# Sliding-window attention units inside a stream of matrix products: each unit's transposition moved one step nearer to its softmax

**Profile.** One profiled execution on the slowest core, in us unless ns is written; L12 is line 12 of the kernel. 1 busy time (PEld: TensorE's weight loads), 2 busy tenths in 40 slices (PEclk: granted clock), 3 DMA queues, 4 the chain that ended last, 5 costly groups with the idle time before them and its releaser, 6 DMA issues. The chain is left out here.

```text
span 2559.6 us, 33468 instructions
## 1 busy us (share of the span) xinstructions
PE 2445.6 (96%) x12473; PEld 1953.8 (76%) x12473; DVE 1262.8 (49%) x2342; ACT 952.4 (37%) x1490; POOL 1228.7 (48%) x1594
## 2 busy tenths in 40 slices
PE   7999999999999999999999999998888998999998
PEld 5787777888888778876788878877565667788887
DVE  6983653442335668356343243356688844512211
ACT  5333442432322533344232232254336755523321
POOL 3443435555556635353555555565333332555543
PEclk9999999999999999999999999999988999999999
DMA  4232222333322332222233322223210011223222
GB/s 156 83 88 66 87 63 86 105 110 99 99 99 85 104 85 77 81 83 62 88 107 119 100 87 99 93 97 108 90 55 7 2 34 42 96 94 101 96 98 83
DMA packets 80289, 218.60 MB, mean 85 GB/s; under 512 B 15744, under 2 KB 25344, under 8 KB 79616
## 3 DMA queue, kind: packets, MB, share of 16 engines
q1 hardware_dynamic: 60912, 200.96, 24.3%
q10 hardware_dynamic: 19216, 15.51, 2.2%
HBM read 207.78 MB, written 2.10 MB: 82 GB/s over the span
## 5 line engine op out<-in xcount | busy, mean ns | idle before, releaser
L906 POOL TENSOR_TENSOR w_lo<-w_raw,w_hi 128x256 fp32r<-128x256 f32 (+1 forms) x1482 | 1157.7, 811 | 1202.3 <-ACT w_hi L1471 1202.2
L967 PE MATMUL psG<-h_hi,w_hi 128*128 128x512 f32 x1880 | 752.2, 400 | 12.6 <-POOL h_lo L913 3.5
L968 PE MATMUL psG<-h_lo,w_hi 128*128 128x512 f32 x1880 | 736.7, 392 | 0.0
L969 PE MATMUL psG<-h_hi,w_lo 128*128 128x512 f32 x1880 | 735.9, 391 | 0.0
L1471 ACT ACTIVATE w_hi<-w_raw 128x1024 fp32r<-128x1024 f32 (+4 forms) x417 | 404.0, 969 | 501.4 <-PE psG L969 485.3
L967 PEld LDWEIGHTS psG<-h_hi,w_hi 128*128 128x128 f32 x1880 | 356.0, 189 | 105.3 <-issue 17.7
L969 PEld LDWEIGHTS psG<-h_hi,w_lo 128*128 128x128 f32 x1880 | 355.5, 189 | 75.4
L968 PEld LDWEIGHTS psG<-h_lo,w_hi 128*128 128x128 f32 x1880 | 356.0, 189 | 73.1 <-issue 2.7
L967 PE MATMUL psG<-m_hi,w_hi 128*128 128x512 f32 x800 | 311.9, 390 | 1.1 <-DVE m_lo L1951 1.1
L969 PE MATMUL psG<-m_hi,w_lo 128*128 128x512 f32 x800 | 311.5, 389 | 0.0
L968 PE MATMUL psG<-m_lo,w_hi 128*128 128x512 f32 x800 | 311.4, 389 | 0.0
(11 more groups left out here) (356 smaller groups left out, 2718.7 us busy)
## 6 DMA issues: line engine op xcount, KB each, us to landing
w_raw<-wstream SPq DMA_DIRECT2D x327, 512.0 KB, 3.3
w_raw<-wstream SPq DMA_DIRECT2D x64, 256.0 KB, 2.6
w_raw<-wstream SPq DMA_DIRECT2D x16, 384.0 KB, 3.0
work_b<-work_b ACTq DMA_DIRECT2D x16, 256.0 KB, 3.7
work_b<-cmpw ACTq DMA_DIRECT2D x2, 2048.0 KB, 8.2
x<-xT SPq DMA_DIRECT2D x4, 512.0 KB, 7.9
small_work<-ssmp ACTq DMA_DIRECT2D x8, 256.0 KB, 2.6
outT<-x SPq DMA_DIRECT2D x1, 2048.0 KB, 6.3
```

Source lines behind the costliest of these rows:

```text
L906: ins = pool.tensor_tensor(lo[:, c], w[:, c], hi[:, c].bitcast(F32), ALU.subtract)
L967: pe.matmul(out, whi, hi, start=(k == 0), stop=False)
L968: pe.matmul(out, whi, lo, start=False, stop=False)
L969: ins = pe.matmul(out, wlo, hi, start=False, stop=(k == K - 1))
```

**Old kernel.**

| stage | engine | lines | what |
|---|---|---|---|
| `unit_scores` | PE | L1124 | 2 score products into `psS` |
| `unit_max` | DVE | L2276 | mask and maximum, writes the scores to the buffer `probs(u)` |
| `unit_exp` | ACT | L1645, L1646, L1649 | exponentials and sums |
| `unit_scale` | DVE | L1951, L2305, L1958 | denominator, reciprocal, two scalings by it |
| `unit_transpose` | PE | L1145 | 4 transpositions into `psT` (2 for the first four units) |
| `unit_copy` | ACT | L1663 | `psT` to the buffer of transposed probabilities |
| `unit_pv` | PE | L1176 | value products into `psO` |
| `unit_out` | DVE | L2322, L1951 | high and low part of the output into `b_hi`, `b_lo` |

**Reference program.**

```
q, k, v = ...                       # 8 query heads, 2 key/value heads, width 64
s = einsum("bnqkgd,bnskd->bnkgqs", qb, kb) * (HEAD_DIM ** -0.5)   # 128 queries against a band of 256 keys
s = where(mask, s, NEG_INF)
m = maximum(max(s), sink)
p = exp(s - m)
denom = sum(p) + exp(sink - m)
o = einsum("bnkgqs,bnskd->bnqkgd", p / denom, vb)
y_attn = o @ w_attn_o
merged = gates[0] * y_attn + gates[1] * y_conv + gates[2] * y_ssm
```

**Modification.** Each unit is transposed in the step that follows its scaling at once, instead of one step later. Copy, value product and output follow one step earlier too. One step falls away at the end, and two buffers for the probabilities are used instead of three (`ahead`, which sets how far `unit_max` may run before a transposition, goes from 2 to 1 for these units).

```diff
     def step(unit):
-        return [("unit", unit)] if unit <= UNITS_SW + 2 else []
+        return [("unit", unit)] if unit <= UNITS_SW + 1 else []
...
             if u["kind"] == "sw":
-                p = work(TS, 1604, [P, 2, 2 * P]) if n % 3 == 2 else work(R, 3072 + 512 * (n % 3), [P, 2, 2 * P])
+                p = work(R, 3072 + 512 * (n % 2), [P, 2, 2 * P])
...
         def ahead(u):
-            return {"sw": 2, "x": 2}.get(u["kind"], 3)
+            return {"sw": 1, "x": 2}.get(u["kind"], 3)
...
                 if i + 1 < UNITS_SW:
                     unit_scores(us[i + 1])
+                if 0 <= i < UNITS_SW:
+                    unit_transpose(us[i])
                 if 1 <= i <= UNITS_SW:
-                    unit_transpose(us[i - 1])
-                if 2 <= i <= UNITS_SW + 1:
-                    unit_pv(us[i - 2])
+                    unit_pv(us[i - 1])
...
-                if 1 <= i <= UNITS_SW:
-                    unit_copy(us[i - 1])
+                if 0 <= i < UNITS_SW:
+                    unit_copy(us[i])
...
-                if UNITS_SW <= i < UNITS_SW + 3:
-                    unit_out(us[i - 3])
+                if UNITS_SW <= i < UNITS_SW + 2:
+                    unit_out(us[i - 2])
...
             def unit_out_and_scale(l, i):
-                if i >= 3:
-                    unit_out(us[i - 3])
+                if i >= 2:
+                    unit_out(us[i - 2])
                 unit_scale(us[i])
```

More of the change, by code:

```diff
@@ L144, in mixer_plan @@
         plan += job("g0", i) + job("ao", i)
-    assert t == SSM_LAST + 1 and unit + 1 >= UNITS_SW + 2
+    assert t == SSM_LAST + 1 and unit + 1 >= UNITS_SW + 1
     return plan
```

**Estimate beforehand.** TensorE was taken to bound the kernel, so new waits cost in full. Waits of +27.9 and clock of +13.0 gave +40.9 on the median 2565.72: 2606 us, own range 2596 to 2614, whole range 2584 to 2620.

**Outcome.** New time over old: 1.0182, so slower.

The changed kernel takes 2611.8 us (median of 4 runs, 2607.7 to 2614.0; all 13 executions of it on record have the median 2613.8) against 2565.8 for the kernel before: 46.0 us more, ratio 1.0182 (95% interval 1.0167 to 1.0199). Forecast were 2606 and 40.9 more. The profiled execution has a span of 2612.9 against 2559.6, which is 53.3 more: it is one of the slower executions of the changed kernel, against the fastest of the kernel before. So sums from the trace come out some us higher than the difference of the medians.

The account below looks back on a forecast made before the run.

Parts of the forecast that it names:

- The six waits: Transposes in steps 2, 4, 7, 9, 12, 14 of each layer wait for VectorE's scaling: four of 4.06, 3.26, 2.46 us.
- Their sum: Net waits per layer: 11.2+2.72+2.46-2.42 = 13.96 us; over two layers +27.9 us.
- step 4: Sliding-window step behind an out product: transposes wait 3.26 us for the scaling, a net loss of 2.72 us per layer.
- the scores of step 2: Their own wait of 1.23 us stays, less 0.37 for the value product moved ahead; the step's net loss is 2.46 us.
- The clock: TensorE at half clock behind the long waits: ten drops at 1.45 us, less step 17's one, +13.0 us (-1.45 to +18.7).
- Step 17: Value product behind the last out product moves to step 16, its 2.42 us wait for unit 14's output goes: -2.42 per layer.
- Steps behind gates: Steps whose product is a gate: scaling is done before TensorE arrives, 1.4 to 3.4 us to spare; no wait, costed at nothing.
- Nothing was given back later: Later parts of the kernel recover none of the added waiting, since TensorE is the queue that ends last.
- That the clock would mostly hold: Rival 1: the waits come, but transposes and value products in between keep the clock up; 2592 us, chance 0.19.
- That only the old waits would go: Rival 3: scaling is ready when TensorE arrives, both layers lose their 9.1 us of idle; 2546 us, chance 0.02.
- Waits behind gates: Rival 2: exponentials stand behind the late copy on ScalarE, 1 us of wait in each of ten gate steps; 2616 us, chance 0.06.
- The shorter scalings: Low end: scaling apart from GpSimd's low parts makes ten cases 0.6 to 1.0 us shorter each, -8 us in all at most.

Follow-up runs that it names:

- the output experiment: Changed kernel with the two unit_out instructions put behind the scaling in steps 4, 7, 9, 12 and 14: 2600.7 us, ratio 1.0143.
- the wait alone: Kernel before plus one wait of TensorE, ahead of transposing unit i-1, for the scaling of unit i in steps 2, 4, 7, 9, 12, 14: 2620.3 us.
- the waits filled: Changed kernel with unread matrix products put ahead of the transposition in six steps of each layer: 2588.0 us, ratio 1.0089.
- the kernel before with all moved ahead: Kernel before with unit_out and scaling ahead of taking the out product, and outputs of units 14 and 15 moved ahead too: 2547.7 us, ratio 0.9927.
- the same cure: Kernel before with only unit_out and scaling moved ahead of taking the out product in steps 2, 4, 7, 9, 12, 14: 2553.3 us, ratio 0.9952.

**Why the prediction was right, and where its sizes were off.**

The changed kernel lost where, and by what, it was forecast to lose; the total came out 5 us low because two errors partly cancelled. That it came so close is luck: the waits were put too high, and the clock's share at about half of what it was.

**The six waits.** Forecast were 4.06 four times, 3.26, 2.46; seen 3.87 to 3.92, 2.69 (3.08 in the second layer) and 2.43. They are what the page of stretches shows as idle, 21.2 and 21.6 where 22.9 was forecast. That they come from VectorE's order is shown from two sides: taking instructions out from ahead of the scaling shortens them by as much (0.69 in the output experiment), and putting the scaling first leaves 0.45. That they are the loss is shown by the wait alone, which makes all of it.

**Their sum** was forecast as +27.9. With the waits filled and the clock at 1.00 the two stretches are 156.13+156.48-145.56-144.11 = 22.9 longer; one drop of the kernel before (1.45) is no longer in it, so the waiting costs 24.4. The step was mis-sized by 3.5. One part of it is the handover: I took 0.14, and scaling to transposition took 0.05. Another is step 4, where scaling ended earlier than in the row I used: 3.40 behind the scores (299.75 to 303.15) where 3.89 was forecast. In the second layer it was 3.79. And the scores of step 2 wait 0.60, where 1.23-0.37 = 0.86 was forecast.

**The clock** was forecast as +13.0: ten drops at 1.45, less one. This was the larger error. All twelve waits came with a drop, the 2.43 ones as well as the 3.87 ones, and half of them brought about 6.9 us at 1.2 GHz, not 3.4. Against the kernel with filled waits the stretches of the changed one are 13.05+13.35 = 26.4 longer, 2.2 for each wait (in the medians 23.8, 2.0 each). Less the 1.45 of the drop that goes, that is 25.0 in the place of 13.0. The sum allowed for twelve drops of 3.4 us at most (+18.7); it had the price of one drop from the earlier trace rows, where each happened to last 3.4. The trace of the kernel before has a low stretch of 6.8 us as well, around its wait of 5.53 that ends at 2155.41, and the rows left it out.

The Trainium skill (TensorE: Matmul & The Clock Gate, "Why this matters for your kernels") warns of long idle gaps between bursts, since one brings the clock down. The nine waits of 3.08 us and more agree with it. The three of 2.43 and 2.69 us are shorter than the gaps that its row means, so a drop with every one of the twelve was not its rule, as the prediction had it; they brought the clock down all the same. The wait of 3.06 in the kernel with the wait alone did not.

**Step 17** went as forecast: the value product moved to step 16 and waits for nothing (414.81). **Steps behind gates** don't wait: none is in the list of waits. **The third buffer** cost nothing, shown by putting it back. **Nothing was given back later**: the part behind the first stretch is 2.2 us longer, the part behind the second 0.6.

**The rivals.** That the clock would mostly hold is refuted. That only the old waits would go is refuted for this change, since VectorE can't scale before it took the out product. With the scaling ahead of the taking the waits for `unit_out` are gone in the changed kernel too, but 5.3 us for the scaling stay; only the kernel before with all moved ahead comes near that rival's idle time (2547.7). Waits behind gates never showed, and TensorE waited for no weights.

**The shorter scalings** which I allowed for at the low end (-8 us) did not come with the change, since the shift keeps GpSimd's low parts beside them (1.31 against 1.34). They came when the scaling was moved (0.74). The Trainium skill (SBUF — State Buffer, "SBUF: two separate sides") has VectorE and GpSimd share one pair of ports, which a VectorE instruction in a two-port mode, or one of GpSimd, holds to its end. The two durations of the same instructions agree with it; that the scaling runs in such a mode no run shows.

What stays open: what sets the moment at which the clock falls, and so whether a wait brings 6.8 us, 3.4 or nothing. The length goes with that moment, not with the step. Over the sliding-window stretches of all nine kernels here, 51 drops came with waits. The 14 that began 0.27 us or more before TensorE resumed lasted 6.8 us; the 37 that began later lasted 3.4. With three buffers the long ones are in steps 2, 4 and 14 of the first layer and in step 12 alone of the second. No run was made that varies only the place of a wait. Nor was the filling tried with other amounts of work.

**What to carry to other kernels.**

Before moving a consumer nearer to its producer, list what the producing engine has queued ahead of the producing instruction, and from when: here the softmax was ready, and its last step stood 3 us behind a product's end that it had nothing to do with. The fix was to reorder that engine's queue (0.7% faster than the kernel before), not to change the depth of the pipeline. And price a wait of TensorE of 2.7 us and more as the wait plus about 2 us lost to slow matmuls (37 of the 38 such waits in these stretches came with a drop); one of 2.3 to 2.4 us may go without (4 of 16 did). Where a wait can't be avoided, filling it with work that nobody reads can pay: here it bought back half of the loss.

**What the hardware showed that I had not expected.**

- Waits of only 2.43 us came with some 6.9 us at 1.2 GHz, as much as with any longer one, and waits of 1.96 and 1.83 us (output behind the scaling) with 3.4. The waits of 0.2 to 0.6 left by the filling leave the clock at 1.00, and so do those of 1.19 of the kernel before. In between it goes either way: the wait of 2.42 in step 17 brought a drop in one of two cases in the kernel before, in neither with the same cure in it, in both with the wait alone.
- The addition that ends a denominator on VectorE, two elements per partition, takes 0.16 us, but 0.59 where GpSimd is at work beside it (329.89 in the kernel after). The reciprocal of the same size right behind it takes 0.17 in either case.
